# A hybrid RG-LRU and Conformer layer on 8 cores: the last down tile in two column halves, chunk 0's MLP sums one tile later, two turned tiles ahead of the branch's sums

## The chip, the cores and the metric

One Trainium2 chip, all 8 cores, each with its own stretch of tokens. The time is device microseconds of the slowest core. Engines: PE is TensorE (matmul), DVE VectorE, ACT ScalarE, POOL GpSimd, SP SyncE, which issues most of the DMAs.

## The reference, cut to what matters

One layer of a streaming encoder. Each core handles 2048 main tokens of a prompt stream, 64 tokens of a running stream and what precedes them (a state pass over 2064 tokens for the recurrence, 32 for the convolution).

```python
hn = _rmsnorm(x, norm_mix)
xr, gate, glu_v, glu_g = jnp.split(hn @ w_in, ...)
hr, new_h = _rglru(causal_dwconv(xr), h_state, ...)
y_rnn = hr * jax.nn.gelu(gate)
v = glu_v * jax.nn.sigmoid(glu_g)
vc, new_dw = _causal_dwconv(v, dw_state, dw_w, dw_b)
y_conv = jax.nn.silu(_layernorm(vc, ln_conv_g, ln_conv_b))
mix = jnp.concatenate([_rmsnorm(y_rnn, out_norm_rnn), _rmsnorm(y_conv, out_norm_conv)], axis=-1)
x = x + mix @ w_out
hm = _rmsnorm(x, norm_mlp)
x = x + jnp.square(jax.nn.relu(hm @ w_up)) @ w_down
y = _rmsnorm(x, norm_final)
```

The model width is 1024 (8 blocks of 128), each branch has 512 channels (4 blocks), the MLP 4096 (32 blocks).

## The kernel before, in words

Channels lie on the 128 partitions, tokens along the free dimension. The main tokens go in five chunks (`MCH`, c = 0 to 4) of 400, 428, 428, 428 and 428 columns. Every engine has its program written out by hand, and waits are counts on semaphores named after the engine that raises them (`p_` PE, `a_` ACT, `v_` DVE, `d_` DMA). Each matmul tile takes one of PE's result banks. The list `tiles` names all tiles in PE's order with the semaphore count that frees the bank; `bank(...)` checks that PE takes them in that order and waits for the bank's former tile.

**Branch part.** For each chunk PE projects the inputs. `turn(c)` (L482) makes four turned tiles "tv" per chunk, a re-ordering of the gated values by small matrices, 4 matmuls each; ACT copies tiles 0 and 1 away (`turn_copy`, L767), DVE 2 and 3 (L1189). Tiles 2 and 3 of chunk 4 take the banks of the first gate tiles, so they wait for ACT's first two gelus. `dwconv(S, gs)` (L472) is the depthwise convolution in two stretches of columns, S = 0 (314) and S = 1 (222); its second stretch waits for all copies of chunk 4's turned tiles. ACT takes its results out (`dw_evac`, L804 and L809); for group 6 of S = 1 ACT waits for the spill of `gg` (the gelu values of chunk 4, a DMA issued by SP after the last gelu). `rms_c0` (L512) sums the squares of the first stretch's branch output over the partitions in four batches, from a ring of two slots: ACT's square of batch 2 (`square_yc0`, L834) waits until PE has summed batch 0. On ACT the order is: squares and silus of four batches, four gelus (L786), `rstd_k(0)` (a table load, Ln, Exp), the two turned copies.

The order on PE around it: `xr_h(4)`, `gate_h(4)`, `rms_c0()`, `turn(4)`, then `dwconv(1, ...)`.

**MLP part.** From L620 on PE runs for each chunk 32 "up" tiles (8 matmuls each, L639) and 8 down tiles dn(c, m) (32 matmuls each, L658). ACT applies relu (L1030), DVE and POOL square (L1467, L1563). DVE scales each down tile by the row of 1/(mean square) and adds the residual (`add_down`, L1315 and L1317). Between the down tiles stand, for chunk 0, `stat_m(0)` (sM, the mean square of x over 8 blocks, L393; its squares are ACT's `square_x1`, L872, and its Ln and Exp `rstd_m`, L881 and L883), and for the next chunk `rms_r(c+1)` (rR, L393 with 4 matmuls), the 8 output tiles (`outproj`, L537) and `stat_m(c+1)`. `rms_r(1)` waits for ACT's `square_yr(1)` (L853), which waits for sM's sums, stands behind `rstd_m(0)` on ACT, and waits for DVE's `y_rnn(1)` (L1292), which waits for the DMA that loads `gg` for chunk 1.

```python
                    if m == 0 and c == 0:
                        stat_m(0)
                    if m == 1 and more:
                        rms_r(c + 1)
```

**The end.** For the last chunk ACT squares each down tile as it comes (L1065), `stat_f(4)` (sF, L552) sums the 8 squared blocks, waiting for each, ACT makes Ln and Exp of the whole row (`rstd_f`, L681 and L683), DVE multiplies the eight blocks (`final_norm`, L1323), and SP stores two blocks at a time (`store_y`, L1639).

## Time and profile before

| what | us |
|---|---|
| median of 3 runs | 924.73 |
| the runs | 922.6, 924.73, 925.56 |
| profiled execution, its own time | 920.29 |
| its span on the slowest core, core 2 | 918.8 |
| spans of cores 0 to 7 | 911.1, 913.5, 918.8, 918.5, 914.4, 915.6, 911.7, 910.0 |
| busy on core 2: PE, DVE, ACT, POOL | 823.8, 478.6, 431.2, 63.0 |
| share of PE in the chain that ended last | 70% |

Times in the views count from the span's start. The profiled execution is one execution; 920.29 is its own time, 1.5 us more than the span of its slowest core. A row of the timeline gives the start, the length, the engine and line, what is written and read, the count, and in brackets how long the engine stood idle ahead of it and what ended that.

### The profile page before, as it was taken

To read this page: it belongs to the slowest core of one execution; us is meant where nothing else is said; L and a number is where in the kernel's file an instruction comes from. 1 tells how busy PE (TensorE), PEld (TensorE's weight loads), DVE (VectorE), ACT (ScalarE), POOL (GpSimd) and SP (SyncE) were. 2 spreads that over 40 slices of the span, in tenths; PEclk is the share of its full clock that TensorE was granted. 3 is DMA by queue.
4 is the path that set the end of the run, shared out by engine and by line. 5 is a ranking of instruction groups with operands and counts; after the bars stand their busy time and mean duration, and the time that the engine had idled before them with its cause. 6 is when DMAs were issued, how large, how long until landed. Compare 5 with 4: busy or idle time off the path is not lost.

```text
span 918.8 us, 13719 instructions; the slowest of 8 cores (910.0 to 918.8 us)
## 1 busy us (share of the span) xinstructions
PE 823.8 (90%) x4580; PEld 448.3 (49%) x4580; DVE 478.6 (52%) x764; ACT 431.2 (47%) x670; POOL 63.0 (7%) x67
## 2 busy tenths in 40 slices
PE   1872999899978898889999999999999999999994
PEld 0430455445544664445555555554555545555552
DVE  6478457677549476555225741267422684225223
ACT  2595445775766857653146431474314743143100
POOL 0000000000001001020001200012000120001000
PEclk9976899999999999999999999999999999999998
DMA  8898259989966789999446964469744597455242
GB/s 244 172 245 148 53 94 224 140 129 146 160 174 95 148 115 264 287 205 294 141 141 184 263 233 140 149 185 255 235 147 153 164 217 265 148 173 168 89 147 76
DMA packets 64418, 161.03 MB, mean 175 GB/s; under 512 B 15968, under 2 KB 49248, under 8 KB 52064
## 3 DMA queue, kind: packets, MB, share of 16 engines
q1 hardware_dynamic: 56688, 137.66, 52.1%
q0 software_dynamic: 7664, 22.51, 18.3%
q8 instruction: 39, 0.64, 0.3%
q14 instruction: 27, 0.22, 0.1%
HBM read 161.00 MB, written 34.25 MB: 213 GB/s over the span
## 4 chain that ended last, share of the span: by engine, by line
PE 70%; DMA 11%; DVE 8%; ACT 5%; issue 4%; SPq 1%; DVEq 0%; ACTq 0%
PE ps L658 23%; PE ps L639 19%; PE ps L415 11%; PE ps L537 5%; DMA wup_b<-r 3%; PE ps L393 3%; DVE ti L1151 3%; PE ps L433 2%; DMA r<-wup_b 2%; PE ps L452 2%; DMA yc_spill<-xall 2%; DMA r<-w_in_a 2%; PE ps L472 2%; DMA gg_spill<-r 1%; PE ps L482 1%
## 5 line engine op out<-in xcount | busy, mean ns | idle before, releaser
L639 PE MATMUL ps<-hn,r 128*128 128x428 bf16 (+1 forms) x1280 | 237.0, 345 | 5.0 <-ACT hn L866 2.9
L658 PE MATMUL ps<-r 128*128 128x428 bf16 (+1 forms) x1280 | 233.3, 341 | 5.9 <-DVE r L1467 5.9
L639 PEld LDWEIGHTS ps<-hn,r 128*128 128x128 bf16 x1280 | 125.5, 98 | 111.7 <-issue 10.8
L658 PEld LDWEIGHTS ps<-r 128*128 128x128 bf16 x1280 | 124.0, 97 | 112.7 <-issue 8.2
L1030 ACT ACTIVATE r<-ps 128x428 f32<-128x428 f32 (+1 forms) x160 | 81.9, 521 | 129.7 <-PE ps L639 111.1
L1467 DVE TENSOR_TENSOR r<-ps,r 128x428 bf16<-128x428 f32 (+1 forms) x120 | 70.8, 596 | 102.0 <-ACT r L1030 102.0
L415 PE MATMUL ps<-hn,r 128*128 128x428 bf16 (+2 forms) x480 | 92.1, 346 | 1.5 <-DVE r L1205 1.3
L1563 POOL TENSOR_TENSOR r<-r 128x428 bf16<-128x428 f32 (+1 forms) x40 | 48.6, 1215 | 482.4 <-ACT r L1030 482.4
L415 PEld LDWEIGHTS ps<-hn,r 128*128 128x128 bf16 x480 | 47.2, 99 | 41.7 <-issue 3.8
L1315 DVE TENSOR_TENSOR ps<-ps,rsH 128x428 f32<-128x428 f32 (+1 forms) x24 | 14.6, 610 | 90.0 <-PE ps L658 90.0
L537 PE MATMUL ps<-r 128*128 128x428 bf16 (+1 forms) x320 | 58.2, 341 | 1.6 <-DVE r L1194 1.6
L393 PE MATMUL ps<-xall,onesM 128*128 128x428 bf16 (+3 forms) x112 | 28.3, 406 | 29.5 <-DVE xall L1081 17.9
L866 ACT ACTIVATE hn<-xall,cvec_s 128x428 bf16<-128x428 f32 (+1 forms) x40 | 25.7, 646 | 57.9 <-DVE xall L1307 57.7
L677 ACT ACT_TABLE_LOAD x39 | 50.0, 1283 | 1.7 <-PEq L105 1.1
L433 PE MATMUL ps<-hn,r 128*128 128x428 bf16 (+1 forms) x160 | 34.0, 355 | 13.5 <-DVE r L1073 12.8
L1151 DVE TENSOR_TENSOR_SCAN ti<-ta,hcar,ti 128x416 f32<-128x416 f32 (+5 forms) x44 | 45.0, 1061 | 1.7
L537 PEld LDWEIGHTS ps<-r 128*128 128x128 bf16 x320 | 31.0, 97 | 28.1 <-issue 2.0
L1315 DVE TENSOR_TENSOR ps<-ps,m_t 128x428 f32<-128x428 f32 x16 | 10.0, 624 | 57.1 <-PE ps L658 57.1
L1307 DVE TENSOR_TENSOR xall<-ps,xall 128x428 f32<-128x428 f32 (+1 forms) x40 | 23.6, 596 | 25.7 <-PE ps L537 25.3
L472 PE MATMUL ps<-r 128*128 128x314 bf16 (+1 forms) x288 | 35.8, 277 | 1.2 <-DVE r L1189 0.9
L415 PE MATMUL ps<-xall,r 128*128 128x416 bf16 (+1 forms) x160 | 33.5, 375 | 2.7 <-DVE r L1350 2.7
L393 PEld LDWEIGHTS ps<-xall,onesM 128*128 128x128 bf16 x112 | 11.8, 109 | 42.6 <-issue 36.6
(136 smaller groups left out, 865.7 us busy)
## 6 DMA issues: line engine op xcount, KB each, us to landing
r<-wdn_b SPq DMA_DIRECT2D x40, 1024.0 KB, 5.5
r<-wup_b SPq DMA_DIRECT2D x36, 1024.0 KB, 6.3
xall<-xT SPq DMA_DIRECT2D x8, 1712.0 KB, 16.3
wdn_b<-w_dn POOLq DMA_DIRECT2D x8, 1024.0 KB, 16.3
r<-w_in_b SPq DMA_DIRECT2D x8, 768.0 KB, 12.5
yT<-xall SPq DMA_DIRECT2D x3, 1712.0 KB, 16.0
wup_b<-w_up POOLq DMA_DIRECT2D x4, 1024.0 KB, 12.0
r<-w_up POOLq DMA_DIRECT2D x4, 1024.0 KB, 17.6
```

The costliest lines, as they stand in the source:

```text
L393: ins = e.matmul(b[:, :n], lhsT=ones[:], rhs=buf[:, k, :n], start=(i == 0), stop=(i == len(ks) - 1))
L415: ins = e.matmul(b[:, :n], lhsT=w[:, k, j * 128:(j + 1) * 128], rhs=buf[:, k, o:o + n], start=(k == 0), stop=(k == 7))
L433: ins = e.matmul(b[:, :n], lhsT=w_g[:, k, j * 128:(j + 1) * 128], rhs=hn[:, k, :n], start=(k == 0), stop=(k == 7))
L472: ins = e.matmul(b[:, :n], lhsT=Wph[:, g * SHIFTS + d, :], rhs=VP[:, g, HC + o - d:HC + o - d + n], start=(d == 0), stop=(d == SHIFTS - 1))
L537: ins = e.matmul(b[:, :n], lhsT=w_out[:, k, m * 128:(m + 1) * 128], rhs=mix[:, k, :n], start=(i == 0), stop=(i == 7))
L639: ins = e.matmul(b[:, :n], lhsT=wu[U % 4][:, k, mi * 128:(mi + 1) * 128], rhs=hn[:, k, :n], start=(k == 0), stop=(k == 7))
L658: ins = e.matmul(b[:, :n], lhsT=wd[(U + 2) % 3][:, k, :], rhs=hT[:, k, :n], start=(k == 0), stop=(k == 31))
L677: e.preload_act_table_set(name)
L1030: e.activation(out=t_relu[F % 3][:, :n], in_=bank_of("up", F)[:, :n], func=AF.Relu).then_inc(a_relu, 1)
L1151: e.tensor_tensor_scan(out=ti[:, j, o:o + n], data0=ta[:, j, o:o + n], data1=ti[:, j, o:o + n], initial=init, op0=ALU.mult, op1=ALU.add).t ...
L1467: e.tensor_tensor(out=hT[:, f, :n], in0=bank_of("up", F)[:, :n], in1=t_relu[F % 3][:, :n], op=ALU.mult).then_inc(v_h2, 1)
L1563: e.tensor_tensor(out=hT[:, f, :n], in0=t_relu[F % 3][:, :n], in1=t_relu[F % 3][:, :n], op=ALU.mult).then_inc(g_h2, 1)
```

## The change

It has three parts. The last down tile, dn(4, 7), is made in two column halves of 214 (`down_last` on PE, `down_half` on DVE), each with its own square, sums, Ln, Exp, eight products (`final_half`) and two stores of four blocks; on PE both halves of the tile come first, then both halves of the sums. `stat_m(0)` moves behind dn(0, 1), ahead of `rms_r(1)`. `turn(4)` is cut: tiles 0 and 1 go ahead of `rms_c0()`, tiles 2 and 3 stay behind it.

```diff
--- before.py
+++ after.py
@@ -351,8 +351,8 @@
                 if f in GATES_AT and more:
                     tiles += t_gates(c + 6)[2 * GATES_AT.index(f):][:2]
             for m in range(8):
-                tiles += [(("dn", c, m), (v_dn, 8 * c + m + 1))]
-                if m == 0 and c == 0:
+                tiles += [(("dn", c, m), (v_dn, 8 * c + m + 1))] if (c, m) != (NM - 1, 7) else [(("dn", c, 7, h), (v_dn, 8 * c + 8 + h)) for h in range(2)]
+                if m == 1 and c == 0:
                     tiles += [(("sM", 0), (a_lrm, 1))]
                 if m == 1 and more:
                     tiles += [(("rR", c + 1), (a_lrr, c + 2))]
@@ -360,7 +360,7 @@
                     tiles += t_out(c + 1)
                 if m == 6 and more:
                     tiles += [(("sM", c + 1), (a_lrm, c + 2))]
-        tiles += [(("sF", NM - 1), (a_lrf, NM))]
+        tiles += [(("sF", NM - 1, h), (a_lrf, NM + h)) for h in range(2)]
         tile_at = {key: t for t, (key, _) in enumerate(tiles)}
 
         def bank_at(t):
@@ -372,6 +372,10 @@
         for t in range(len(tiles)):
             free_at.append(held.get(bank_at(t)))
             held[bank_at(t)] = tiles[t][1]
+
+        def half(h):
+
+            return (0, MCH[NM - 1][1] // 2) if h == 0 else (MCH[NM - 1][1] // 2, MCH[NM - 1][1])
 
         def bank_of(*key):
             return ps[bank_at(tile_at[key])]
@@ -472,9 +476,9 @@
                         ins = e.matmul(b[:, :n], lhsT=Wph[:, g * SHIFTS + d, :], rhs=VP[:, g, HC + o - d:HC + o - d + n], start=(d == 0), stop=(d == SHIFTS - 1))
                     ins.then_inc(p_dw, 1)
 
-            def turn(c):
+            def turn(c, rows=range(4)):
                 n = full_n(c) if c < NM - 1 else full_n(c) + HALO
-                for i in range(4):
+                for i in rows:
                     b = bank("tv", c, i)
                     if i == 0:
                         e.wait_ge(v_glu, 4 * c + 4)
@@ -542,15 +546,28 @@
                 stat(bank("sM", c), MCH[c][1], ys, onesM, range(8)).then_inc(p_sm, 1)
 
             def stat_f(c):
-                b = bank("sF", c)
-                n = MCH[c][1]
-                if c < NM - 1:
-                    e.wait_ge(a_sqf, c + 1)
-                for k in range(8):
-                    if c == NM - 1:
-                        e.wait_ge(a_sqf, c + k + 1)
-                    ins = e.matmul(b[:, :n], lhsT=onesM[:], rhs=ys[:, k, :n], start=(k == 0), stop=(k == 7))
-                ins.then_inc(p_sf, 1)
+                e.wait_ge(a_sqf, c + 1)
+                stat(bank("sF", c), MCH[c][1], ys, onesM, range(8)).then_inc(p_sf, 1)
+
+            def down_last():
+
+                c, n = NM - 1, MCH[NM - 1][1]
+                U = 8 * c + 7
+                e.wait_ge(d_wd[(U + 2) % 3], 16 * (U // 3 + 1))
+                for h in range(2):
+                    o, z = half(h)
+                    b = bank("dn", c, 7, h)
+                    for k in range(32):
+                        ins = e.matmul(b[:, :z - o], lhsT=wd[(U + 2) % 3][:, k, :], rhs=hT[:, k, o:z], start=(k == 0), stop=(k == 31))
+                    ins.then_inc(p_dn, 1)
+                for h in range(2):
+                    o, z = half(h)
+                    b = bank("sF", c, h)
+                    for k in range(8):
+                        if h == 0 or k == 7:
+                            e.wait_ge(a_sqf, c + k + 1 + h)
+                        ins = e.matmul(b[:, :z - o], lhsT=onesM[:], rhs=ys[:, k, o:z], start=(k == 0), stop=(k == 7))
+                    ins.then_inc(p_sf, 1)
 
             e.wait_ge(v_ini, 1)
             stat_p(0)
@@ -608,8 +625,9 @@
             glu_h(4, [1, 2, 3])
             xr_h(4)
             gate_h(4)
+            turn(4, range(2))
             rms_c0()
-            turn(4)
+            turn(4, range(2, 4))
             for g in range(16):
                 dwconv(1, [g])
                 if g == 7:
@@ -646,7 +664,7 @@
                         conv4(c + 6)
                     if g == 1 and c > 0:
                         stat_f(c - 1)
-                for m in range(8):
+                for m in range(8 if more else 7):
                     U = 8 * c + m
                     e.wait_ge(d_wd[(U + 2) % 3], 16 * (U // 3 + 1))
                     b = bank("dn", c, m)
@@ -657,7 +675,7 @@
                             e.wait_ge(g_h2, F // 4 + 1)
                         ins = e.matmul(b[:, :n], lhsT=wd[(U + 2) % 3][:, k, :], rhs=hT[:, k, :n], start=(k == 0), stop=(k == 31))
                     ins.then_inc(p_dn, 1)
-                    if m == 0 and c == 0:
+                    if m == 1 and c == 0:
                         stat_m(0)
                     if m == 1 and more:
                         rms_r(c + 1)
@@ -665,7 +683,7 @@
                         outproj(c + 1)
                     if m == 6 and more:
                         stat_m(c + 1)
-            stat_f(NM - 1)
+            down_last()
 
 
         @block.scalar
@@ -1059,12 +1077,21 @@
                     square_x1(c + 1)
                     rstd_m(c + 1)
             c, n = NM - 1, MCH[NM - 1][1]
-            for m in range(8):
+            for m in range(7):
                 e.wait_ge(v_dn, 8 * c + m + 1)
                 e.wait_ge(p_sf, c)
                 e.activation(out=ys[:, m, :n], in_=xb[c % 2][:, m, :n], func=AF.Square).then_inc(a_sqf, 1)
-            rstd_f(c)
-
+            for h in range(2):
+                o, z = half(h)
+                e.wait_ge(v_dn, 8 * c + 8 + h)
+                e.activation(out=ys[:, 7, o:z], in_=xb[c % 2][:, 7, o:z], func=AF.Square).then_inc(a_sqf, 1)
+                tables(SET_LN)
+                e.wait_ge(p_sf, c + 1 + h)
+                if h == 0:
+                    e.wait_ge(v_fin, 8 * c)
+                e.activation(out=rc_t[:, o:z], in_=bank_of("sF", c, h)[:, :z - o], func=AF.Ln, bias=cv(CV_EPS)).then_inc(a_lrf, 1)
+                e.wait_ge(a_lrf, c + 1 + h)
+                e.activation(out=rc_t[:, o:z], in_=rc_t[:, o:z], func=AF.Exp, scale=-0.5).then_inc(a_rsf, 1)
 
         @block.vector
         def _(e):
@@ -1315,6 +1342,23 @@
                 e.tensor_tensor(out=b[:, :n], in0=b[:, :n], in1=rs2[c % 2][:, :n], op=ALU.mult).then_inc(v_dns, 1)
                 e.wait_ge(v_dns, 8 * c + m + 1)
                 e.tensor_tensor(out=xb[c % 2][:, m, :n], in0=b[:, :n], in1=xb[c % 2][:, m, :n], op=ALU.add).then_inc(v_dn, 1)
+
+            def down_half(h):
+                c = NM - 1
+                o, z = half(h)
+                b = bank_of("dn", c, 7, h)
+                e.wait_ge(p_dn, 8 * c + 8 + h)
+                e.tensor_tensor(out=b[:, :z - o], in0=b[:, :z - o], in1=rs2[c % 2][:, o:z], op=ALU.mult).then_inc(v_dns, 1)
+                e.wait_ge(v_dns, 8 * c + 8 + h)
+                e.tensor_tensor(out=xb[c % 2][:, 7, o:z], in0=b[:, :z - o], in1=xb[c % 2][:, 7, o:z], op=ALU.add).then_inc(v_dn, 1)
+
+            def final_half(h):
+                c = NM - 1
+                o, z = half(h)
+                e.wait_ge(a_rsf, c + 1 + h)
+                for k in range(8):
+                    e.scalar_tensor_tensor(out=xb[c % 2][:, k, o:z], in0=xb[c % 2][:, k, o:z], scalar=cv(CV_GFIN + k), in1=rc_t[:, o:z],
+                                           op0=ALU.mult, op1=ALU.mult).then_inc(v_fin, 1)
 
             def final_norm(c, ks):
                 n = MCH[c][1]
@@ -1490,14 +1534,17 @@
                     if f == 31 and more:
                         y_rnn(c + 1)
                         mix_c(c + 1)
-                for m in range(8):
+                for m in range(8 if more else 7):
                     add_down(c, m)
                     if m == 1 and more:
                         mix_r(c + 1)
                     if m == 2 and more:
                         for mm in range(8):
                             add_x1(c + 1, mm)
-            final_norm(NM - 1, range(8))
+            down_half(0)
+            down_half(1)
+            final_half(0)
+            final_half(1)
 
 
         @block.gpsimd
@@ -1723,8 +1770,12 @@
             e.wait_ge(v_stv, 4)
             e.wait_ge(v_sth, 1)
             e.dma_start(out=st_d, in_=stt[:].rearrange("p a b c -> p (a b c)")).then_inc(d_st, 16)
-            for k in range(0, 8, 2):
-                store_y(NM - 1, k, k + 2)
+            c0 = MCH[NM - 1][0]
+            for h in range(2):
+                o, z = half(h)
+                for k in range(0, 8, 4):
+                    e.wait_ge(v_fin, 8 * (NM - 1) + 8 * h + k + 4)
+                    e.dma_start(out=yT_v[:, k:k + 4, c0 + o:c0 + z], in_=xb[(NM - 1) % 2][:, k:k + 4, o:z]).then_inc(d_y[(NM - 1) % 2], 16)
             e.wait_ge(d_st, 16)
             e.wait_ge(d_y[1], 16 * 2)
             e.wait_ge(d_y[0], 16 * 6)
```

## Rows read from the trace of the kernel before

**Rows 1.** Cores view: span and mean granted clock.
```profile
core 2: 918.8 us, clock 0.967
```

**Rows 2.** Timeline of core 2, the end: start, us, engine, line, what.
```profile
903.24 1.43 PE L552 MATMUL ps<-xall,onesM 128*128 128x428 bf16 x7
...
905.68 0.34 PE L552 MATMUL ps<-xall,onesM 128*128 128x428 bf16 x1 [1.01 <-ACT xall L1065]
906.17 0.62 ACT L681 ACTIVATE rc_t<-ps,cvec_s 128x428 f32<-128x428 f32 x1 [0.64 <-PE ps L552]
906.88 0.56 ACT L683 ACTIVATE rc_t<-rc_t 128x428 f32<-128x428 f32 x1
907.54 4.69 DVE L1323 SCALAR_TENSOR_TENSOR xall<-xall,cvec_s,rc_t 128x428 f32<-128x428 f32 x8 [2.72 <-ACT rc_t L683]
908.85 3.84 SPq L1639 DMA_DIRECT2D yT<-xall  x4
```

**Rows 3.** Timeline of core 2, the first down stage of chunk 0.
```profile
411.72 2.83 PE L393 MATMUL ps<-xall,onesM 128*128 128x400 bf16 x8 [2.73 <-ACT xall L872]
...
414.64 0.59 ACT L881 ACTIVATE rsH<-ps,cvec_s 128x400 f32<-128x400 f32 x1 [1.87 <-PE ps L393]
...
416.12 1.94 DVE L1292 TENSOR_TENSOR ti<-ti,xc 128x1712 f32<-128x1712 f32 x1 [8.21 <-DMA xc<-gg_spill]
...
418.26 1.63 ACT L853 ACTIVATE xall<-ti 128x1712 bf16<-128x1712 f32 x1 [2.40 <-DVE ti L1292]
...
420.24 0.89 PE L393 MATMUL ps<-xall,onesC 128*128 128x428 bf16 x4
...
420.97 5.57 PE L658 MATMUL ps<-r 128*128 128x400 bf16 x32
```

**Rows 4.** Timeline of core 2, branch sums and turned tiles of chunk 4.
```profile
296.38 1.25 ACT L834 ACTIVATE r<-xall 128x1256 bf16<-128x1256 f32 x1 [6.50 <-PE ps L512]
...
301.82 5.04 PE L482 MATMUL ps<-r,turnw 128*128 128x460 bf16 x16
...
306.53 0.98 ACT L767 ACTIVATE r<-ps 128x460 bf16<-128x460 f32 x2
...
307.76 3.60 PE L472 MATMUL ps<-r 128*128 128x222 bf16 x36 [0.90 <-DVE r L1189]
...
317.80 0.45 ACT L804 ACTIVATE r<-ps,cvec_s 128x222 f32<-128x222 f32 x1 [3.46 <-DMA gg_spill<-r]
```

**Rows 5.** DMA queues, core 2, 295 to 304: packets, MB, share of engines.
```profile
q0 software_dynamic: 399, 1.44, 102.2%
q1 hardware_dynamic: 90, 0.08, 3.3%
```

**Rows 6.** Windows of core 2: busy per engine, then PEclk, DMA share, GB/s.
```profile
411.50:414.50 3.00, 2.78 (x9) 1.31 (x10) 0.00 (x0) 1.27 (x1) 0.00 (x0) 0.51 0.90 225
```

**Rows 7.** Timeline of core 4, the same stage.
```profile
414.19 1.11 PE L393 MATMUL ps<-xall,onesC 128*128 128x428 bf16 x4 [3.52 <-ACT xall L853]
...
415.10 7.07 PE L658 MATMUL ps<-r 128*128 128x400 bf16 x32
```

**Rows 8.** Timeline of core 7, the same stage.
```profile
413.32 0.89 PE L393 MATMUL ps<-xall,onesC 128*128 128x428 bf16 x4 [2.30 <-ACT xall L853]
```

**Rows 9.** Timeline of core 2, DVE, products of 222 columns.
```profile
373.75 1.52 DVE L1285 SCALAR_TENSOR_TENSOR xall<-r,cvec_s,mean_t 128x222 bf16<-128x222 f32 x4
```

**Rows 10.** Line L683, core 2: ns min/median/max; least is 222 columns.
```profile
L683 ACT ACTIVATE rc_t<-rc_t x7: 389/559/559, 276.8 to 906.9; 128x428 f32<-128x428 f32 x4, 128x314 f32<-128x314 f32 x1, 128x222 f32<-128x222 f32 x1, 128x400 f32<-128x400 f32 x1
```

**Rows 11.** DMA issues of core 2: count, KB each, median us to landing.
```profile
yT<-xall SPq DMA_DIRECT2D x4, 428.0 KB, 5.4
```

**Rows 12.** DMA issues of core 0, its last stores.
```profile
yT<-xall SPq DMA_DIRECT2D x4, 428.0 KB, 2.9
```

**Rows 13.** DMA view of core 2, 260 to 262.5: GB/s in 40 slices, packets.
```profile
GB/s 386 362 362 364 338 301 405 354 357 388 349 312 364 364 351 325 366 325 311 298 311 284 311 270 204 247 260 219 233 137 151 96 69 68 55 41 69 27 41 41
DMA packets 652, 0.63 MB, mean 253 GB/s; under 512 B 29, under 2 KB 652, under 8 KB 652
```

## The prediction

> **What bounds the kernel now.** I read the cores first. Cores 2 and 3 end last, and core 2 [rows 1] carries the argument. Next I read the end of its span [rows 2]. TensorE (PE) finishes the last down tile where the final sums start, at 903.24; seven of the eight sums fill the next 1.4 us, the eighth waits until 905.68 for the squares of tile 7, and then one thing follows another: Ln, Exp, eight products on VectorE (DVE) in 4.69 us to 912.23, and the rest up to the span's end (918.8) is stores landing. So 15.6 us at the end hold almost no matmuls.
>
> Then I read the two places in the middle that the change touches, in order of time. In the first down stage of chunk 0 [rows 3] PE stands 2.73 us, from 408.99 to 411.72, until ScalarE (ACT) has squared the chunk for sM; the eight sums then take 2.83 us. A few rows further `rms_r(1)` starts at 420.24 with no idle. Its input looks harmless only because dn(0,1) covers it: the load of gg ends at 416.1, DVE multiplies until 418.06, ACT squares from 418.26 to 419.89. These two waits end 0.35 us from where PE arrives.
>
> In the turn stage [rows 4] ACT idles 6.50 us until PE gives it the first branch sums; at 296.38 it goes on, and from there to its turned copies' end at 307.51 it does one thing after another for 11.1 us. PE's dwconv(1) starts at 307.76. ACT stops again until 317.80, 3.46 us, for the spill of gg. Before that the DMA rings are full: the software queue's packets take 102% of the sixteen engines and the spills' queue gets 3% [rows 5].
>
> **Two turned tiles ahead of the sums.** Nothing is added; eight matmuls of 460 columns move in front of `rms_c0`. At 0.182 us per 428 columns (1.43 less 0.34, over six gaps) [rows 2] they take 1.56 us; at the pace of the sixteen turned ones, 5.04 us [rows 4], half is 2.5. The wait they were meant to fill is not PE's alone: ACT's third square needs a ring slot that the first sums release. So ACT's chain starts 1.56 us later and, being serial, ends 1.56 later, at 309.1; the two turned tiles are early, but their copies stand behind ACT's Exp. dwconv(1) goes from 307.76 to 309.2. No wait is added on SP or POOL; the spill of gg is issued 1.56 us later, since it waits for the last gelu. What hides all this is the spill's landing at 317.8: 3.46 less 1.56 leaves 1.9 us (0.9 with the upper price). I hold the landing for unmoved, because the queue ahead of it is full [rows 5]. Cost: +0.2, between 0 and +1.6 (cover gone: the whole shift).
>
> **Chunk 0's sums behind the second down tile.** Removed: 2.73 us of standing, and the slow pace after it. That pace is the lower of the two clock levels: the granted clock is 0.51 from 411.5 to 414.5 [rows 6], 1.2 GHz for 2.4. Now dn(0,1) starts at 408.99 and, at 5.57 us as dn(0,2) [rows 3], ends at 414.56; eight sums at 0.174 end at 415.95. Behind them stands `rms_r(1)`. ACT does Ln, Exp (0.59 and a like one) until about 417.3, but its next square still waits for DVE's product, which waits for the load of gg. The square ends at 419.89 as before; with a hop of 0.15 (906.02 to 906.17) [rows 2] `rms_r(1)` starts at 420.04 and not 420.24. The dn wait is thus not removed but moved: PE now stands 4.1 us in one piece, from 415.95.
>
> What such a stand costs afterwards is seen on core 4 [rows 7]: after 3.52 us `rms_r(1)` and dn(0,2) go from 414.19 to 422.17, 7.98 us; on core 2 they take 6.30 (420.24 to 426.54). On core 7, after 2.30 us, the four sums keep 0.89 [rows 8]. 4.1 is nearest to core 4, so I take 7.98: dn(0,2) ends at 428.02 instead of 426.54, **+1.5**. Bounds: -0.2 if the clock holds as on core 7; +3.2 if the low clock lasts twice as long as on core 4. Behind the waiting PE stand dn(0,2) and the output tiles; DVE's add_down(0,0) needs the Exp at 417.3 and comes at 420.4 anyway, so it hides that delay. dn(0,1)'s end 5.7 us earlier lets SP issue the load of dn(0,4)'s weights earlier; eight output tiles lie before their use, so nobody gains. From here on PE is dense to the end, so the 1.5 us stays.
>
> **The last tile in halves.** PE: 64 matmuls of 214 columns for 32 of 428. The nearest row is 36 of 222 columns in 3.60 us [rows 4], 0.1 each with the drain, 0.0956 without: 6.12 for 5.82, so PE is done at 903.54 instead of 903.24, +0.3 at most. Half 0's multiply, add and square lie beside half 1's matmuls. Its eight sums, 0.93 with drain, end at 904.47. Hop, Ln (0.45, an estimate from 0.62 less what Exp saves), Exp (0.39 at 222 columns [rows 10] for 0.56), hops: DVE starts at 905.64 and not 907.54. Half 1's square comes behind half 0's Exp on ACT, so its sums, Ln and Exp end near 907.5, while DVE is still on half 0 until 908.7: hidden. Sixteen products at 0.38 (four of 222 columns in 1.52 [rows 9]) take 6.08 for 4.69. DVE ends at 911.7, or 911.6 with 214 columns, **0.6 earlier**, not 1.9: halving the width saves a third of each product, not half.
>
> The first store leaves after four products, at 907.3 for 908.85, 1.55 earlier; the last 0.6 earlier. Bytes per store stay, in rows of 856 bytes instead of 1712. From last product to span end is 6.6 us; a store of 428 KB lands in 5.4 us on core 2 and in 2.9 on core 0 [rows 11, 12], so core 2's stores wait on each other. If the last issue decides, -0.6; if the queue decides, the first issue, -1.55; if the crowding goes away too, -0.6 - 2.5 = -3.1. I take **-1.5**, since core 2's landing is the crowded one.
>
> For the shorter rows: a stretch whose packets average 966 bytes (0.63 MB in 652) moved some 349 GB/s in its first half [rows 13], so I charge nothing. The Trainium skill (Perfetto Trace Analysis, "DMA Optimizations") says that transfers under 2 KB pay a significant overhead each; by that rule halving the rows would cost, and the sum would be that of the third rival. These rows speak against it.
>
> **Sum.** +0.2 + 1.5 - 1.5 = +0.2 us on 920.29, the profiled execution's own time (span 918.8). That one is 4.4 us faster than the median of the runs, 924.73, so the forecast for the median is **924.9**: no change that can be told. A measurement of this kernel can tell about 0.3%, 2.8 us.
>
> **Rivals.** (1) *The end pays in full.* Store crowding dissolves (-3.1) and the clock holds in chunk 0 (-0.2): 921.4. For it: core 0's 2.9 us. Against: cores 2 and 3 store at the same time, and core 4 shows the fall after a shorter stand. Chance 0.13.
> (2) *ACT's delay passes.* The turn stage decides if dwconv(1)'s sixth evacuation ends after the spill of gg lands, or the spill lands 1.56 later with its issue. Then everything behind is 1.56 later, and if PE stands long enough ahead of dwconv(1) to lose its clock, core 4's 1.7 more (7.98 less 6.30): +3.3 beside the other two terms, 928.0. For it: ACT stops for that very spill [rows 4]. Against: 1.9 us of cover and a full ring. Chance 0.15.
> (3) *Stores go by packets.* Twice the packets at the same time each: landing 10.8 for 5.4, +5.4 - 0.6 = +4.8 in place of -1.5: 931.2. Against: [rows 13]. Chance 0.04.
> (4) *The end gains nothing.* The change then does not do what it says: DVE ends 0.6 earlier and the last store, crowded as before, lands that much slower; +1.7, 926.4. Chance 0.10.
>
> **How the numbers follow.** My forecast has 0.58. Low end: the first rival, 921.4. High end: turned tiles at +1.6, chunk 0's sums between 1.5 and 3.2, the end at -0.6 give +2.5 to +4.2; I stop at 928.4, past the second rival, leaving out the third and the far ends. Faster by over 0.3% (below 922.0): most of rival 1 and a thin tail of the forecast, 0.13. Slower (above 927.5): rival 2 with the clock lost, 0.09, rival 3, 0.04, the forecast's tail, 0.04: 0.17. Same: 0.70.
>
> **What would show it.** Right: dn(0,1) follows dn(0,0) with no idle; PE then stands some 4 us ahead of `rms_r(1)`, put down to ACT's square, with a granted clock near 0.6 behind it; ACT's third square waits about 8 us instead of 6.5 and dwconv(1) starts near 309.2, with ACT's wait for the gg spill shrunk to about 2 us; the products run sixteen times at 0.36 to 0.38; the first store leaves about 1.5 us earlier relative to the last matmul. Wrong: no idle ahead of `rms_r(1)`, or the wait for the gg spill as long as before at a later hour, or stores landing much slower than 5.4 us.

## The result and the profile after

The change makes the kernel slower: 928.62 us median (924.18 to 1060.76, 22 runs) for 923.93 (920.17 to 931.07, 22 runs), ratio 1.0049 with a 95% interval of 1.0031 to 1.0067. That is 0.2 us outside the range given. The ratio leaves out executions in which the cores of half the chip ran at a lower clock, such as that of 1060.76 us. The profiled execution took 924.18 us.

The cores view of the changed kernel; [rows 1] had 918.8 us on core 2, which was then the slowest.

```profile
core 2: 917.3 us, clock 0.964
...
core 7: 922.5 us, clock 0.959
```

Because the slowest core differs, I cut every core's timeline at the same events and took means over the eight cores (us, one profiled execution of each kernel; the end of dn(0,2) is the start of the next matmul):

| stretch | before | after | difference |
|---|---|---|---|
| up to the end of chunk 4's gate matmuls | 296.68 | 295.72 | -0.96 |
| to the first matmul of dwconv(1) | 12.19 | 13.75 | +1.56 |
| to dn(0,0) | 90.87 | 90.86 | -0.01 |
| to `rms_r(1)` | 16.82 | 17.87 | +1.05 |
| to the end of dn(0,2) | 6.35 | 7.71 | +1.36 |
| to the first final sum | 476.85 | 476.93 | +0.08 |
| to the end of the last product | 9.00 | 7.79 | -1.21 |
| to the end of the span | 5.45 | 8.98 | +3.53 |
| span | 914.20 | 919.61 | +5.41 |

The first line lies ahead of everything that changed, and the third mixes two things that are parted below. Now the three places, first the turn stage of core 2 in the changed kernel, for [rows 4].

```profile
297.24 1.25 ACT L852 ACTIVATE r<-xall 128x1256 bf16<-128x1256 f32 x1 [8.17 <-PE ps L516]
...
307.39 0.98 ACT L785 ACTIVATE r<-ps 128x460 bf16<-128x460 f32 x2
...
308.62 5.09 PE L476 MATMUL ps<-r 128*128 128x222 bf16 x36 [1.42 <-ACT r L785]
```

ACT's third square waits 8.17 us for 6.50, and PE waits 1.42 ahead of dwconv(1), for ACT instead of DVE. What was not there before is the 5.09 us of the first 36 matmuls, 3.60 in [rows 4]. The windows of the same core (PE's busy time stands second, PEclk third from the end) go with it: PE, which had little to do from 299 on, runs at half clock, the lower level of 1.2 GHz, and gets 2.4 GHz back only inside dwconv(1).

```profile
299.00:304.00 5.00, 1.56 (x8) 0.50 (x7) 0.73 (x1) 4.88 (x8) 0.00 (x0) 0.75 1.04 173
304.00:308.60 4.60, 3.20 (x8) 0.96 (x9) 1.93 (x4) 4.48 (x9) 0.00 (x0) 0.50 0.98 166
308.60:313.60 5.00, 4.98 (x37) 4.40 (x38) 1.75 (x6) 3.40 (x7) 0.00 (x0) 0.69 0.94 236
```

The clock of core 2 fell before the change too, but there it was back when dwconv(1) began:

```profile
303.00:307.00 4.00, 3.86 (x13) 1.36 (x11) 0.67 (x2) 3.88 (x8) 0.00 (x0) 0.66 1.02 173
307.70:311.40 3.70, 3.64 (x39) 3.67 (x40) 2.46 (x7) 3.55 (x7) 0.00 (x0) 1.00 1.00 166
```

The first down stage of chunk 0, core 2 of the changed kernel, for [rows 3]:

```profile
411.28 1.94 DVE L1319 TENSOR_TENSOR ti<-ti,xc 128x1712 f32<-128x1712 f32 x1 [5.72 <-DMA xc<-gg_spill]
...
411.90 1.52 PE L397 MATMUL ps<-xall,onesM 128*128 128x400 bf16 x8
...
414.20 0.54 ACT L901 ACTIVATE rsH<-rsH 128x400 f32<-128x400 f32 x1
414.64 1.61 ACT L871 ACTIVATE xall<-ti 128x1712 bf16<-128x1712 f32 x1
...
416.50 0.89 PE L397 MATMUL ps<-xall,onesC 128*128 128x428 bf16 x4 [3.09 <-ACT xall L871]
417.23 7.25 PE L676 MATMUL ps<-r 128*128 128x400 bf16 x32
```

The sums no longer wait. The stand (PE idle ahead of `rms_r(1)`) is in one piece, 3.09 us, and here DVE's product ends at 413.22, before ACT is free: not the load of gg holds PE, but ACT's Ln, Exp and square in a row behind the sums. dn(0,2) then takes 7.25 us for 5.57.

The end of core 2, for [rows 2]:

```profile
901.40 1.54 PE L569 MATMUL ps<-xall,onesM 128*128 128x214 bf16 x15
...
903.47 5.72 DVE L1360 SCALAR_TENSOR_TENSOR xall<-xall,cvec_s,rc_t 128x214 f32<-128x214 f32 x16 [0.92 <-ACT rc_t L1094]
...
905.04 4.62 SPq L1778 DMA_DIRECT2D yT<-xall  x4
```

The chain does better than forecast: products start 2.07 us behind the first sum (4.30 before) and take 5.72 without a gap. But the last product ends at 909.19 and the span at 917.3. The DMA view of core 7, 905 to 925 us in 40 slices, shows what such stores do: 344 GB/s for one slice, then mostly 86 to 181.

```profile
GB/s 0 0 0 0 0 0 87 344 173 111 86 113 120 110 104 113 108 122 120 111 159 144 171 149 161 134 161 181 175 139 96 14 2 0 0 16 0 0 0 0
DMA packets 2113, 1.76 MB, mean 88 GB/s; under 512 B 64, under 2 KB 2112, under 8 KB 2112
```

For comparison the DMA view of core 2 before, 905 to 920 us, one of four cores (2 to 5) that took 6.4 to 7.1 us from the last product to the end even then, where the others took 3.7 to 4.7:

```profile
GB/s 0 0 0 0 0 0 0 0 0 0 0 0 96 365 361 356 365 306 215 210 215 260 274 247 233 247 237 247 265 128 41 9 0 0 0 0 0 22 0 0
DMA packets 1089, 1.76 MB, mean 117 GB/s; under 512 B 64, under 2 KB 1088, under 8 KB 1088
```

### The profile page after: what moved, and what is told of

The parts are those of the page before. It is cut to its first block, busy times and chain, and to the rows that moved or that the text cites. A ratio compares the mean times of both kernels' runs of the same rounds, so it can differ in the third digit from the quotient of the medians.

```text
span 922.5 us, 13820 instructions; the slowest of 8 cores (915.0 to 922.5 us)
## 1 busy us (share of the span) xinstructions
PE 826.1 (90%) x4620; PEld 453.5 (49%) x4620; DVE 480.0 (52%) x774; ACT 431.8 (47%) x673; POOL 62.9 (7%) x67
## 4 chain that ended last, share of the span: by engine, by line
PE 76%; DVE 9%; ACT 7%; issue 4%; DMA 2%; SPq 0%; DVEq 0%; ACTq 0%
PE ps L676 22%; PE ps L657 20%; PE ps L419 11%; PE ps L541 6%; PE ps L397 4%; PE ps L476 3%; DVE ti L1178 3%; PE ps L456 2%; PE ps L437 2%; DMA r<-w_in_a 2%; ACT L695 1%; PE ps L486 1%; DVE ti L1171 1%; ACT r L844 1%; DVE r L1100 1%
## 5 line engine op out<-in xcount | busy, mean ns | idle before, releaser
L676 PE MATMUL ps<-r 128*128 128x428 bf16 (+1 forms) x1248 | 228.7, 343 | 6.0 <-DVE r L1511 6.0
L676 PEld LDWEIGHTS ps<-r 128*128 128x128 bf16 x1248 | 121.3, 97 | 110.6 <-issue 9.3
L541 PE MATMUL ps<-r 128*128 128x428 bf16 (+1 forms) x320 | 58.2, 341 | 1.6 <-DVE r L1221 1.6
L397 PE MATMUL ps<-xall,onesM 128*128 128x428 bf16 (+3 forms) x144 | 34.3, 389 | 27.2 <-DVE xall L1108 18.3
L884 ACT ACTIVATE hn<-xall,cvec_s 128x428 bf16<-128x428 f32 (+1 forms) x40 | 25.6, 646 | 59.7 <-DVE xall L1334 59.5
L541 PEld LDWEIGHTS ps<-r 128*128 128x128 bf16 x320 | 31.0, 97 | 28.1 <-issue 2.0
L1334 DVE TENSOR_TENSOR xall<-ps,xall 128x428 f32<-128x428 f32 (+1 forms) x40 | 23.5, 596 | 25.8 <-PE ps L541 24.4
L397 PEld LDWEIGHTS ps<-xall,onesM 128*128 128x128 bf16 x144 | 14.9, 106 | 42.4 <-issue 33.6
```

Source lines behind the costliest of these rows:

```text
L397: ins = e.matmul(b[:, :n], lhsT=ones[:], rhs=buf[:, k, :n], start=(i == 0), stop=(i == len(ks) - 1))
L541: ins = e.matmul(b[:, :n], lhsT=w_out[:, k, m * 128:(m + 1) * 128], rhs=mix[:, k, :n], start=(i == 0), stop=(i == 7))
L676: ins = e.matmul(b[:, :n], lhsT=wd[(U + 2) % 3][:, k, :], rhs=hT[:, k, :n], start=(k == 0), stop=(k == 31))
```

## The experiments

In each, "landing" is the stretch from the end of the last product to the end of the span, as mean over the cores of one profiled execution (before 5.45 us, changed kernel 8.98). A ratio is that of the time to runs of the kernel before, with its 95% interval. An "undisturbed" core is one on which PE waits for no transfer in the stretch.

**Each part alone, and the row length alone.** The first three kernels hold one part of the change each. The fourth is the kernel before with each last store issued as two column halves:

```diff
+            c0, n = MCH[NM - 1]
             for k in range(0, 8, 2):
-                store_y(NM - 1, k, k + 2)
+                e.wait_ge(v_fin, 8 * (NM - 1) + k + 2)
+                for o, z in ((0, n // 2), (n // 2, n)):
+                    e.dma_start(out=yT_v[:, k:k + 2, c0 + o:c0 + z], in_=xb[(NM - 1) % 2][:, k:k + 2, o:z]).then_inc(d_y[(NM - 1) % 2], 16)
```

Two turned tiles ahead of the branch's sums, alone: 

> Only the two turned tiles go ahead of the branch's sums; the rest is the kernel before. Theory: PE, not the spill of gg, sets the pace of dwconv(1), so nothing covers ACT's delay. From the last gate tile to dwconv(1) 13.7 us on every core for 12.1 before, the first 36 matmuls at about 5.1 us for 3.6, and from the last gate tile to the first down tile 104.3 us on cores whose transfers do not hold them, for 101.0: +3.3 there, and +1.5 to +3.3 in the time. Rival, the recorded forecast: the spill's landing covers it; dwconv(1) starts 1.6 later but the first down tile starts as before, +0.2.

Measured 1.0028 [0.9994, 1.0063]. From the gates to dn(0,0) all cores take at least 104.3 us; cores 4, 6 and 7 of the kernel before, which no transfer held up there, took 100.9 to 101.0, so the cost is 3.3 us. The means bear it out: 104.6 to 106.3 us in the three kernels with this part, 101.6 to 103.8 in the sixteen that keep the old order.

Chunk 0's sums behind the second down tile, alone: 

> Only chunk 0's sums go behind the second down tile. Theory: PE stands about 3.1 us ahead of rms_r(1), set by ACT's Ln, Exp and square behind the sums and no longer by the load of gg, and then works at the lower clock; from the first down tile's start to the end of dn(0,2) 25.6 us in the mean over the cores for 23.2 before, +2.4, and +1 to +2.4 in the time. Rival: that stretch was slow in the changed kernel because the turn stage had shifted the transfers; alone the move costs nothing, 23.2.

Measured 1.0028 [0.9991, 1.0064]. From dn(0,0) to the end of dn(0,2): 26.7 us, 25.6 in the changed kernel, 23.2 before. Two cores of this run took some 5 us more than the others there; without them it is 25.4. 23.2 is a low reference: the fourteen kernels with the old stage have 23.2 to 25.7 (mean 24.5), the four with the sums moved 25.6 to 28.0 (mean 26.8).

The last tile in halves, alone: 

> Only the last down tile is halved, with its chains and its stores in rows of 856 bytes. Theory: the last product comes 7.8 us after the first final sum for 9.0, 1.2 earlier, but the stores land 9.0 us after it for 5.5: +2.3 in the mean over the cores, 0 to +3 in the time. Rival: the stores were late in the changed kernel only because its cores ended closer together; alone they land in about 5.5 and the time is 1.2 lower.

Measured 1.0045 [1.0009, 1.0081]; last product 1.21 us earlier, landing 9.07.

Only the shorter rows: 

> The kernel before with one edit: each of its four last stores goes as two, one per column half, so that rows are 856 bytes and not 1712. Products, sums and chain are unchanged. Theory: two cores that share their memory and store at once are limited by rows; from the last product to the span's end about 9 us in the mean for 5.5, +2 to +4 in the time. Rival: row length does not matter (a spill with rows near that length moved 349 GB/s), and the time is within 0.5 us of before.

Measured 1.0044 [1.0009, 1.0078], landing 10.05 with nothing else changed. The stores are the price of the third part, 4.6 us of it here.

**Undoing the rows.** The last tile in halves with stores of whole rows behind the second half's products:

```diff
-            for h in range(2):
...
+            for k in range(0, 8, 2):
+                e.wait_ge(v_fin, 8 * (NM - 1) + 8 + k + 2)
+                e.dma_start(out=yT_v[:, k:k + 2, c0:c0 + n], in_=xb[(NM - 1) % 2][:, k:k + 2, :n]).then_inc(d_y[(NM - 1) % 2], 16)
```

> The last down tile in halves with its chains as in the change, but its four stores take whole rows again (two blocks each, 1712 bytes), behind the second half's products. Theory (row length under two storing cores is the whole loss): the last product stays at 7.8 us after the first final sum, the stores land 5.5 to 6.7 after it, 13.3 to 14.5 in all for 16.9 with short rows and 14.5 in the kernel before; time 0 to 1.2 below before. Rival: the loss comes from the stores leaving at other times than before, and stays at 9 us of landing.

Measured 0.9988 [0.9963, 1.0013], landing 6.14. The same edit in the whole change:

> The change with one part undone: the last tile's products still come in two column halves, each with its norm chain, but the four last stores go out as two blocks of whole rows (1712 bytes), behind the second half's products. Theory (the short rows cost the end its gain): the stretch from the last product to the end falls from 8.98 us (mean over the cores of the changed kernel) to about 6.1, as it did when the same was done on the last tile alone; everything ahead of the last products stays as in the changed kernel. Time about 2.8 us below the changed kernel, 1.002 of before. Rival (the early start of half the stores is what is worth something, rows are not the price): the stretch stays near 9 or grows, and the time does not fall.

Landing 5.66, but 1.0061 [1.0023, 1.0099] against its runs of before: the time did not fall by the 2.8 us. In this profile the stretches from dwconv(1) to dn(0,0) and from there to `rms_r(1)` are 1.7 and 3.1 us longer than in the changed kernel, so the stage was repaired and the total was not seen to follow; why those stretches were longer was not followed. Taking only the turned tiles back out of the change:

> The change without the two turned tiles ahead of the branch's sums: chunk 0's sums behind the second down tile and the last tile in halves stay. Theory (parts add up on undisturbed cores): from the gates to the first down tile 101.0 us on undisturbed cores as before the change, for 104.3 with it; the stand of about 3.1 us ahead of the RNN sums and the landing of about 9 us stay. Mean span over the cores about 2 to 3 us below the changed kernel's 919.6. Rival (the delay of the turn is absorbed later, at the first down tile): the stretch falls, and the span stays at 919 to 920.

Measured 1.0034 [0.9984, 1.0085]. From the gates to dn(0,0) it is 103.2 us as mean, and 101.05 on its quickest core, as forecast by the theory; but from dn(0,0) to the end of dn(0,2) it is 27.1 us for 25.6, so the mean span, 920.2, is that of the changed kernel and the rival is not refuted by this run.

**Length or address.** Up to here I took the length of the rows for the cause. The next kernels are the fourth of the first set with other cuts: `((0, 236), (236, n))`, four parts of 107, `((0, 235), (235, n))`, `((0, 220), (220, n))`, `((0, 228), (228, n))`. A row of the output is 8448 bytes (264 times 32), so all its rows are cut alike; the last chunk begins 6736 bytes into it, 16 past a multiple of 32, and ends at a multiple of 32. The cuts at 235, 220 and 228 have one execution each, and no ratio.

Cut at 236: 

> The kernel before with each of the four last stores cut in two by columns, not in equal halves but at column 236 of 428, where the row in memory stands at a multiple of 256 bytes: rows of 944 and 768 bytes. Row-length theory: the stretch from the last product to the end is as with the equal halves of 856 bytes (10.05 us, mean over the cores), 9 to 10.5. Alignment rival (it is the cut at an odd address, not the length, that makes the writes dear): the stretch is near that of before, 5.5 to 7.

Landing 5.37, ratio 0.9992 [0.9937, 1.0048]. Rows of 768 and 944 bytes cost nothing to be seen: the length theory is dead. DMA view of core 7, 905 to 917 us:

```profile
GB/s 0 0 0 0 0 0 0 0 6 280 318 314 316 325 337 332 286 224 177 204 224 234 256 317 368 377 361 365 210 26 18 0 0 0 0 0 0 0 0 0
DMA packets 2177, 1.76 MB, mean 147 GB/s; under 512 B 128, under 2 KB 2176, under 8 KB 2176
```

As many packets as in the halves of `n // 2`, at two to three times their rate. Four parts: 

> The kernel before with each of the four last stores cut into four by columns: rows of 428 bytes, sixteen stores. If each row has a price while both cores of a pair store (4096 rows for 2048 with the halves and 1024 with whole rows, which gave 10.05 and 5.45 us), the stretch from the last product to the end is about 10.05 + 2 x 4.6 = 19 us, and the time about 13 us above before. Rival (a second crossing of a size limit only, or the issue of more stores): the stretch stays within 10 to 13 us. If the chip takes rows under 512 bytes worse than in proportion, over 22 us.

Landing 20.65, ratio 1.0123 [1.0048, 1.0198]. The same view of its core 7, 905 to 935 us:

```profile
GB/s 0 169 214 200 140 64 88 71 66 69 77 79 89 62 79 60 74 75 71 118 98 82 69 66 61 50 41 18 1 0 0 0 0 0 0 0 0 0 0 0
```

Cut at 235, one column beside the free one: 

> The kernel before with each of the four last stores cut in two at column 235, one column beside the cut that cost nothing: rows of 940 and 772 bytes, and both sides of the cut at an address that is no multiple of 8 bytes. Address theory (what costs is an edge of a row that falls inside a block of memory): the stretch from the last product to the end is near that of equal halves, 9 to 11 us as mean over the cores. Rival (equal halves were dear for another reason, their length or their order): 5 to 6.5, as with the cut at 236.

Landing 9.74. Four bytes of length decide nothing; the address of the cut does. Cut at 220: 

> The kernel before with each of the four last stores cut in two at column 220, where the address is a multiple of 64 bytes but not of 128: rows of 880 and 832 bytes. If the block is 64 bytes or less, the stretch from the last product to the end is as in the kernel before, 5 to 6.5 us; if it is 128 or 256 bytes, 9 to 11.

Landing 5.78. Cut at 228: 

> The kernel before with each of the four last stores cut in two at column 228, where the address is a multiple of 32 bytes but not of 64: rows of 912 and 800 bytes. If the block is 64 bytes, the stretch from the last product to the end is 9 to 11 us as with the ragged cuts; if it is 32 bytes, 5 to 6.5, as with the cut at a multiple of 64.

Landing 5.66: an edge at a multiple of 32 bytes, and of no more, is free. A multiple of 16 is not enough, since the next kernel gains by taking away an edge that lies at one.

**An edge by itself.** Even before, each row begins inside a block of 32 bytes. This kernel takes that away: the last chunk is laid 44 columns further in a longer output row and stored with four spare columns, and the host joins the pieces.

```diff
-    yT = dram("yT", [D, NOUT], F32, "ExternalOutput")
+    yT = dram("yT", [D, 2176], F32, "ExternalOutput")
...
                 e.wait_ge(v_fin, 8 * c + k1)
+                c0, n = (1728, 432) if c == NM - 1 else (c0, n)
```

> The kernel before with whole rows in the last stores, but the last chunk's columns laid 44 columns further in a longer output row (the host takes the two pieces together again), and four spare columns stored with them, so that each row begins at a multiple of 256 bytes and ends at one of 64. Before, each row begins at 16 bytes past such a block. Theory that each ragged edge has its price, shared with another row or not: one edge 5.45 us, three 10.05, seven 20.65, so none is about 5.45 - 2.3 = 3.2, at least 4 or less, and the time some 1.5 to 2 us below before. Rival (the price is paid only where two rows of the same stretch of time meet inside one block): nothing changes, 5 to 6.

Landing 3.64, 3.49 to 3.88 on the eight cores; ratio 0.9972 [0.9942, 1.0002]. DMA view of core 7, 905 to 917 us:

```profile
GB/s 0 0 0 0 0 0 150 374 369 340 375 392 374 363 375 363 369 357 369 397 380 386 167 0 0 0 0 0 27 0 0 0 0 0 0 0 0 0 0 0
```

The rate stays at 340 to 397 GB/s between the first slice and the last. But the edge does not cost by itself. `down_order`, a run further below, stores exactly as the kernel before, with the ragged edge, and lands in 3.58 us (3.48 to 3.71); its core 2, 910 to 925 us:

```profile
GB/s 0 0 0 0 0 0 0 0 0 0 0 0 0 0 0 0 237 365 338 375 383 370 365 365 356 361 374 388 365 32 0 0 0 22 0 0 0 0 0 0
```

What goes with it is the neighbour. Taken by pairs (cores 0 and 1, 2 and 3, and so on), the two last products of a pair in `down_order` lie 4.4 to 9.2 us apart, each on its core's own timeline. The crowding of [rows 11] needs both, a ragged edge and a neighbour that stores at the same time. By number of ragged edges in a row of the last chunk, in kernels whose tail is otherwise that of before (in the one-edge row the last two columns take in all nine runs of that kind):

| ragged edges | kernels | landing, us | pairs at most 0.35 us apart | pairs over 4.3 us apart |
|---|---|---|---|---|
| 0 | padded | 3.64 | 3.8, 3.9 | none |
| 1 | before; cuts at 236, 220, 228 | 5.45; 5.37, 5.78, 5.66 | 6.2 to 7.0, mean 6.5 (six pairs) | 3.5 to 3.7 (six pairs) |
| 3 | cuts at 214, 235 | 10.05, 9.74 | 11.2, 11.7 | none |
| 7 | four parts | 20.65 | 22.0, 22.1 | none |

(20.65 - 3.64) / 7 is 2.4 us for one edge in each of a core's 1024 rows; in pairs that end together the steps are 2.5 to 2.7 us an edge, from none to seven. The change's three edges cost less, too, where its neighbours are further apart: 11.2 and 10.9 us on cores 6 and 7 (0.8 us apart), 9.3 and 9.2 (1.8), 8.1 and 7.7 (2.8), 8.1 and 7.3 (3.2). So the edges seem to use up something that the two cores of a pair share. The distances came out of the runs and were not set, and what is shared no run shows. The padded kernel also has a longer output row; whether that alone does anything was not tried, but its landing lies where the steps of the other cuts lead.

**The change's tail with a better cut.** The last tile alone, in parts of 236 and 192 columns:

```diff
-            return (0, MCH[NM - 1][1] // 2) if h == 0 else (MCH[NM - 1][1] // 2, MCH[NM - 1][1])
+            return (0, 236) if h == 0 else (236, MCH[NM - 1][1])
```

> The last tile alone in two column parts, each with its norm chain and its two stores, as in the change, but cut at column 236 in place of 214 (rows of 944 and 768 bytes, meeting at a multiple of 256 bytes). Address theory: the chain's gain stays (last product about 1.2 us earlier, 7.8 us behind the first final sum) and the stretch from there to the end is 4.5 to 6 for 9.07 with equal halves; the time is 1 to 2 us below before. Rival (halves whose stores cross those of the partner core cost whatever the cut): 8 to 9.5, and the time 1 to 4 us above before.

Last product 7.89 us behind the first final sum, landing 4.50, ratio 0.9974 [0.995, 0.9997]: the repaired third part beats the kernel before, if narrowly. With 224 and 204 columns and the padded output as well:

> The version that the runs point to: the last tile alone in two column parts (224 and 204 columns), each with its norm chain and its stores, and the last chunk's columns laid 44 further in a longer output row with four spare columns stored, so that all rows (896 and 832 bytes) begin and end at multiples of 64 bytes. The stores start earlier by the chain's gain and run without ragged edges: last product 1.1 us earlier than in the kernel before, and 2.5 to 3.5 us from there to the end for 5.45 before; the time 2.5 to 4 us below before (0.996 to 0.997), and below both repairs alone (0.9972 and 0.9974) by 0.5 us or more. Rival (the two gains don't add, because stores in halves run no faster than 300 GB/s beside the partner core's): the stretch stays at 4 to 5, the time about as with the cut at 236.

Landing 3.83, last product at 7.83; ratio 0.9964 [0.9926, 1.0002]. The gains add only in part: the landing missed 2.5 to 3.5, and the ratio cannot be told from those of its two parts.

**The two stands in the middle.** The first of the branch's four groups of sums ahead of chunk 4's input matmuls, the second ahead of its gate matmuls:

```diff
-            xr_h(4)
-            gate_h(4)
-            rms_c0()
+            rms_c0([0])
+            xr_h(4)
+            rms_c0([1])
+            gate_h(4)
+            rms_c0([2, 3])
```

> The opposite of the turn edit: the first two batches of the branch's sums go ahead of the last input tiles (one before and one behind xr_h(4)), the rest and all turned tiles stay. Theory (ACT's third square waits for PE's first sums, and everything to dwconv(1) is serial behind it): ACT's 6.5 us of idling shrinks to under 1, and from the last gate tile to dwconv(1) 7 to 9 us for 12.1; now the spill of gg does hold ACT's seventh evacuation back, 5 us or more, and PE with it, so from the last gate tile to the first down tile only 0.5 to 2 us are left of it, 99 to 100.5 for 101.0 on undisturbed cores. Rival: the turned tiles themselves set the start of dwconv(1): still 12.

Measured 0.9999 [0.997, 1.0029]. dwconv(1) starts 6.55 us behind the gates for 12.19, but hardly anything is left of it at dn(0,0) (101.9 us as mean for 103.1; 100.8 to 101.0 on its quickest cores, 101.0 before; 99 to 100.5 was expected). ACT and PE of core 2, two timelines:

```profile
312.15 0.44 ACT L811 ACTIVATE r<-ps,cvec_s 128x222 bf16<-128x222 f32 x1
318.19 0.45 ACT L806 ACTIVATE r<-ps,cvec_s 128x222 f32<-128x222 f32 x1 [5.59 <-DMA gg_spill<-r]
```

```profile
304.36 5.25 PE L472 MATMUL ps<-r 128*128 128x222 bf16 x36 [2.15 <-ACT r L769]
...
319.23 0.26 PE L502 MATMUL ps<-r,onesP 128*128 128x222 bf16 x1 [2.64 <-DVE r L1244]
```

Here the spill does hold PE, and the low clock takes part of the gain too. Before the change it held PE on core 2 for 0.51 and 0.36 us, as these rows of PE's timeline say:

```profile
318.84 0.26 PE L502 MATMUL ps<-r,onesP 128*128 128x222 bf16 x1 [0.51 <-DVE r L1242]
...
321.52 0.26 PE L502 MATMUL ps<-r,onesP 128*128 128x222 bf16 x1 [0.36 <-DVE r L1242]
```

The second part again, with chunk 1's square ahead of chunk 0's Ln and Exp on ACT:

```diff
                     square_x1(0)
+                    square_yr(1)
                     rstd_m(0)
...
```

> Chunk 0's sums behind the second down tile as in the change, but ACT squares the branch for rms_r(1) ahead of the Ln and Exp of those sums. Theory (the stand is ACT's chain behind the sums): it shrinks from 3.1 us to about 2.0, the clock does not fall, and from the first down tile to the end of dn(0,2) 22 to 23.5 us on cores whose transfers do not hold them, for 25.1 with the plain move. Rival: the load of gg sets it; the stand stays at 3 us or more.

Measured 1.0016 [0.9983, 1.0049]; from dn(0,0) to the end of dn(0,2) 25.0 us, where 22 to 23.5 was expected of undisturbed cores. Theory and rival each hold on some cores. On core 2 the stand shrinks to 1.98 us and dn(0,2) keeps its clock; on core 3, with a stand of 1.98 us as well, it takes 6.65; on core 7, where the sums were done 4 us earlier, the load of gg (landed at 411.6) holds ACT and so PE for 5.97:

```profile
415.70 0.89 PE L393 MATMUL ps<-xall,onesC 128*128 128x428 bf16 x4 [1.98 <-ACT xall L853]
416.43 5.58 PE L658 MATMUL ps<-r 128*128 128x400 bf16 x32
```

```profile
415.62 1.58 PE L393 MATMUL ps<-xall,onesC 128*128 128x428 bf16 x4 [5.97 <-ACT xall L853]
```

And the second part with `rms_r(1)` and the output tiles one down tile later each (`m == 2` and `m == 3` for chunk 0, in place of 1 and 2):

> In chunk 0 the sums stand behind dn(0,1), rms_r(1) behind dn(0,2) and the output tiles behind dn(0,3), so that a tile lies between every sum and its user. Theory: both stands are gone, from the first down tile's start to the first final sum 497 us in the mean over the cores for 500.0 before; time 2 to 3 below before. Rival: the weights of dn(0,3), now wanted 11.6 us earlier, are not there, and PE stands for the DMA instead: no gain.

Measured 1.0066 [1.0039, 1.0093]. The ACT stand is gone and the weights take its place: four down tiles now come ahead of the output tiles instead of three, and the fourth's weights have not landed. Core 2:

```profile
425.37 0.89 PE L393 MATMUL ps<-xall,onesC 128*128 128x428 bf16 x4
431.09 1.15 PE L658 MATMUL ps<-r 128*128 128x400 bf16 x3 [4.82 <-DMA r<-wdn_b]
```

All eight cores show this wait, 4.8 to 8.4 us long.

## Why the prediction was wrong

**The rows.** The failing step is "so I charge nothing", for the shorter rows. The end was to gain 1.5 us and lost 2.3 (-1.21 + 3.53), the largest part of the sum's error. [rows 13] did move 349 GB/s, and most of its packets in that half are 856-byte rows of chunk 3's `xr_spill`, which by the kernel begin 16 and end 8 bytes past a multiple of 32: rows as ragged as the halves. What the row hardly has is a neighbour busy with the same: core 3's rows of this spill left from 258.0 to 260.7 and core 2's from 259.8 to 262.9, so they met for 0.9 us. The prediction asked neither for the address of a cut nor for the neighbour, and the last stores have both against them. That the neighbour is what spared the spill was not tried. The third rival had the place and the sign, but its mechanism, a price for each packet, is refuted: 2177 packets in 5.37 us landing. Nor do stores of this size show the price in the rule of the Trainium skill (Perfetto Trace Analysis, "DMA Optimizations") that it was tied to: 768 bytes are far under 2 KB. Another page has the number that fits: the Trainium skill (Collectives: The Full Stack, "Rules for kernel authors"), speaking of collectives, wants buffers aligned to 32 bytes, against read-modify-write. The cuts at 228 and 235, 5.66 and 9.74 us, agree with the number, for plain stores. That a read-modify-write is what costs was not seen in any row.

**The crowding.** "core 2's stores wait on each other" was read from [rows 11, 12] and priced at up to 2.5 us. The crowding was there, with core 3, 0.1 us apart, as the partner, and core 0's 2.9 us is that of a core 3.2 us from its neighbour. What was missing is that cutting the rows raises its price: without ragged edges even pairs that end together land in 3.9 us at most.

**The chain at the end.** Mechanism right, size off: 0.6 us earlier was the forecast, 1.21 came. The products took 5.72 us, not 6.08, and the 64 matmuls cost 0.1 where 0.3 was allowed.

**The turned tiles.** ACT's third square at 8 us, dwconv(1) some 1.5 later: both came (8.17; +1.56). The failing step is "What hides all this is the spill's landing at 317.8". That ACT waits there did not make it a cover: PE had banks in hand and stood only 0.87 us for it on core 2, and on cores 4 and 7, where ACT waited 1.83 and 2.12 us for the spill, not at all. So the second rival's mechanism held, the delay with a low clock behind it: 13.74 us less 12.07 up to dwconv(1), and 5.09 less 3.60 behind its start, make 3.2 of the 3.3 us on undisturbed cores. That its total, 928.0, came so near is luck, since it took the other two terms as forecast, and both were off. In the mean over the cores the delay looks like 1.6, because cores 1 to 3 of before stood in the next stretch for a load (2.06 us for an up tile's weights on core 2), which the changed kernel's profile does not show on core 2. Whether the delay itself lets such loads come in time was not tried.

**Chunk 0's sums.** The stand came, shorter than 4.1 us and for another reason: ACT's three operations, not the load of gg. The failing step is "its next square still waits for DVE's product, which waits for the load of gg": the load let DVE start 14.56 us behind dn(0,0) on core 2 before and 12.07 after, and all eight cores show the same stand of 3.09 us. The clock price was right on core 2, 7.25 less 5.57 is 1.68, for 1.7; over the cores it goes from nothing (core 0) to 2.2 (core 6). The term was still mis-sized, 2.4 for 1.5, since it was made against core 2, whose sums ran at low clock before ([rows 3], 2.83 us for 1.52) and got that back. On core 7 [rows 8] the stand was 2.30 and nothing was low: there 0.79 more stand and 1.68 of clock make the 2.4. That the parts add to 2.4 on core 7 does not make 2.4 sharp: the old stage's mean moves by 2.5 us between runs.

On undisturbed cores the parts are +3.3 +2.4 -1.2 +3.5, about 8 us; the mean over the cores rose by 5.4 and the median by 4.7. By the table, 1.0 of the difference lies ahead of every change and 1.7 in the stretches up to dn(0,0), where cores 1 to 3 of the kernel before took 105.4 to 106.7 us for 101. How much of that is luck of one execution is open: the two kernels that undo one part of the whole change did not show its price in their time.

## What to carry to other kernels

Before a store is cut by columns, work out the byte address of the cut: at a multiple of 32 it cost nothing here, at the other places tried some 2.4 us for each thousand rows of a core while the neighbouring core stored too, and the last store of a kernel has nothing to hide it. Read the stores of the two cores of a pair together. A wait in the trace is cover for a delay only if it reaches the engine that sets the end; follow it there first. And take the reference for a difference from several cores: the one that ends last is often the one whose stage was already disturbed.

## What the runs showed that was not expected

A store with 1712-byte rows, already at the tail of the kernel before, ran for most of its length at 210 to 274 GB/s instead of 340 to 397, for 16 bytes of offset and a neighbour that stored at the same time; with the same offset and the neighbour 4.4 us away it ran at 338 to 388. The length of a stand alone did not tell what it cost: one of 3.09 us cost dn(0,2) 1.68 us on core 2 of the changed kernel and nothing on core 0, one of 1.98 us nothing on core 2 of `square_first` and 1.08 us on core 3. And a stretch in which PE was busy only for 1.56 of 5.0 us, its clock at 0.75 as mean, was followed by half clock for 4.6 us, though matmuls filled 3.20 of those.
